# Seven block products in place of eight in the gate and up projections of a two-layer encoder

## The diff under test

Only the FFNs change, with what leads into and out of them.

**Blocks.** The gate and up matrices are taken in column pairs of 256 hidden features (`DP` = 11 pairs `dp`; `kind` 0 is gate, 1 is up). For a pair, the weights are a 2 x 2 matrix of blocks (halves of the 1024 features, halves of the 256 columns) and the activations another (halves of the features, halves of the tokens, 320 each). The four output blocks come from seven block products `j` = 0 to 6. Four of them use sums of weight blocks (`sums`, 128 x 512 elements each, DVE) and four use differences of activation blocks (`diff`, 128 x 1280 elements, made once an FFN by DVE; high part by ACT, low part by DVE). One product is 4 k-tiles x 3 = 12 matmuls of 320 tokens.

**Partial results.** Products accumulate in three PSUM banks of each kind. ACT copies a bank away (a snapshot, `f_snap`, 128 x 320) after j = 0, 1, 2 and 4, and PE goes on adding to the same bank in j = 2, 3, 4 and 6, each of which waits for a snapshot. DVE adds the pieces.

**Ring.** Weight operands, high and low, lie in a ring of seven. When PE has finished operand q, ACT makes the high part of operand q + 7 and DVE the low part, both 128 x 512. POOL no longer makes low parts of FFN weights; it makes all eight low parts of the activations.

**Down.** The down projection is done in six sets, of 2 hidden tiles first and 4 in each later one, all eight output tiles in every set, placed between the pairs (`ffn_order`).

**Transfers.** A pair is one transfer of 1 MB, two output tiles of a down set one of 512 KB (256 KB in the first set), in two slots. A slot is free when the low part of the last operand in it is done (`space`).

**Code.** The loops of the FFNs are gone; every instruction is written out. `xnat` and the small table moved to other buffers.

Its core (pe is TensorE, sp SyncE; each engine has its own `pair_step` and `down_step`; the functions stand in the order SP, POOL, ACT, DVE, PE):

```diff
+    FIRST = (0, 5, 1, 3, 2, 4, 6)
+    X_OF = (0, 3, 4, 2, 5, 1, 6)
+    S_OF = {1: 0, 2: 1, 3: 3, 4: 2}
+    S_COUNT = (1, 3, 2, 4)
+    CYCLE = 4 * RING + KD
+    OPS = 2 * RING + CYCLE * (SETS - 1) + KD
...
+def ffn_order(pair_step, down_step):
+    for j in FIRST:
+        for kind in range(2):
+            pair_step(kind, 0, j)
+    for g in range(SETS):
+        if g < SETS - 1:
+            for j in range(RING):
+                pair_step(0, 2 * g + 1, j)
+        for d in range(KD):
+            down_step(g, d)
+        if g < SETS - 1:
+            for kind, dp in ((1, 2 * g + 1), (0, 2 * g + 2), (1, 2 * g + 2)):
+                for j in range(RING):
+                    pair_step(kind, dp, j)
...
+        def space(load):
+            if load >= 2:
+                sp.wait_ge(f_lo, OPS * f + last_use[load - 2] + 1)
...
+        def pair_step(kind, dp, j):
+            load = load_pair(kind, dp)
+            if j == 0 and load >= skip:
+                space(load)
+                sp.dma_start(raw2[:, load % 2, :].rearrange("p (k c) -> p k c", c=2 * P),
...
+    def x_low_blocks(base):
+        for k in range(KD):
+            pool.wait_ge(xh_ready, base + k + 1)
+            pool.wait_ge(x_ready, base + k + 1)
+            nc.gpsimd.tensor_tensor(x_block(xbl, k), x_res(k), x_block(xbh, k).bitcast(F32),
+                                    ALU.subtract).then_inc(xl_ready, 1)
...
+    def high(f, q):
+        a, x, j = operand[q]
+        if a == 2:
...
+        else:
+            act.wait_ge(f_raw[load_pair(a, x) % 2], raw_count(f, load_pair(a, x)))
+        if q >= RING:
...
+            act.wait_ge(mm_done[(q - 3) // 2], (a_out + A_OUT if f == 1 else b_out + B_OUT) + 1)
+        nc.scalar.activation(high_of(q)[:, 0:tiles_of(q), :], weights_of(q), ACT.Copy).then_inc(f_hi, 1)
+    def high_diff(f, i):
+        act.wait_ge(t_done, 4 * f + i + 1)
+        nc.scalar.activation(xbh[:, 3 + i, :, :], tt[:, i, :, :], ACT.Copy).then_inc(th_ready, 1)
...
+    def ffn(f, finish):
+        def pair_step(kind, dp, j):
...
+            act.wait_ge(f_mm, OPS * f + q + 1)
+            if j == 0:
...
+                nc.scalar.activation(c[:, 0, :], acc(kind, 0), ACT.Copy).then_inc(f_snap, 1)
+            elif j == 1:
+                nc.scalar.activation(c[:, 3, :], acc(kind, 1), ACT.Copy).then_inc(f_snap, 1)
+            elif j == 2:
+                nc.scalar.activation(c[:, 1, :], acc(kind, 0), ACT.Copy).then_inc(f_snap, 1)
+            elif j == 4:
+                nc.scalar.activation(c[:, 2, :], acc(kind, 0), ACT.Copy).then_inc(f_snap, 1)
+            elif j == 6 and kind == 0:
...
+                nc.scalar.activation(sil[:, 2, :], acc(0, 0), ACT.Silu).then_inc(f_c21, 1)
...
+                nc.scalar.activation(sil[:, 0:2, :], c[:, 0:2, :], ACT.Silu).then_inc(silu_done, 1)
...
+                nc.scalar.activation(sil[:, 3, :], c[:, 3, :], ACT.Silu).then_inc(silu_done, 1)
+            elif j == 6:
...
+                nc.scalar.activation(c[:, 2, :], acc(1, 0), ACT.Copy).then_inc(f_c21, 1)
+            high(f, q + RING)
+            if q in (0, 1):
+                high_diff(f, q + 2)
+            if j == 0 and q:
+                late_h(q - 1)
+            if j == 6 and kind and dp == DP - 1:
+                high_h(f, dp)
...
+    def sums(f, kind, dp):
+        load = load_pair(kind, dp)
...
+        a11, a21, a12, a22 = (quarter_of(load, h, c) for h, c in ((0, 0), (0, 1), (1, 0), (1, 1)))
+        s1, s2, s3, s4 = (sum_of(kind, dp, i) for i in range(4))
+        dve.wait_ge(f_raw[load % 2], raw_count(f, load))
...
+            dve.wait_ge(f_lo, OPS * f + op_pair(kind, dp, 0) - 2)
+        nc.vector.tensor_tensor(s1, a21, a22, ALU.add).then_inc(f_s, 1)
+        nc.vector.tensor_tensor(s3, a11, a21, ALU.subtract).then_inc(f_s, 1)
...
+        nc.vector.tensor_tensor(s2, s1, a11, ALU.subtract).then_inc(f_s, 1)
...
+        nc.vector.tensor_tensor(s4, a12, s2, ALU.subtract).then_inc(f_s, 1)
+    def low(f, q):
+        dve.wait_ge(f_hi, OPS * f + q + 1)
+        k = tiles_of(q)
+        nc.vector.tensor_tensor(low_of(q)[:, 0:k, :], weights_of(q), high_of(q)[:, 0:k, :].bitcast(F32),
+                                ALU.subtract).then_inc(f_lo, 1)
+    def diff(f, base, i):
+        lo, hi = xres[:, 0:KH, :], xres[:, KH:KD, :]
+        b11, b12, b21, b22 = (x[:, :, TH * c:TH * (c + 1)] for x in (lo, hi) for c in range(2))
+        dve.wait_ge(x_ready, base + (KD if i else KH))
...
+        x, y = ((b12, b11), (b22, tt[:, 0, :, :]), (b22, b12), (b21, tt[:, 1, :, :]))[i]
+        nc.vector.tensor_tensor(tt[:, i, :, :], x, y, ALU.subtract).then_inc(t_done, 1)
+    def low_diff(f, i):
+        dve.wait_ge(th_ready, 4 * f + i + 1)
+        nc.vector.tensor_tensor(xbl[:, 3 + i, :, :], tt[:, i, :, :], xbh[:, 3 + i, :, :].bitcast(F32),
+                                ALU.subtract).then_inc(tl_ready, 1)
...
+    def ffn(f, base):
+        def pair_step(kind, dp, j):
...
+            dve.wait_ge(f_mm, OPS * f + q + 1)
+            if j == (2 if dp == 0 else 3):
...
+            if j == 4:
+                dve.wait_ge(f_snap, snap_no(f, kind, dp, 3))
+                nc.vector.tensor_tensor(c[:, 3, :], c[:, 2, :], c[:, 3, :], ALU.add).then_inc(f_c22, 1)
+            if j == 5:
+                dve.wait_ge(f_snap, snap_no(f, kind, dp, 0))
+                nc.vector.tensor_tensor(c[:, 0, :], acc(kind, 2), c[:, 0, :], ALU.add).then_inc(f_c11, 1)
+            if j == 6 and kind:
...
+                nc.vector.scalar_tensor_tensor(out=hf, in0=sil, scalar=0.5, in1=c, op0=ALU.mult,
+                                               op1=ALU.mult).then_inc(h_done, 1)
+            next_operand(q)
+            if q == 0:
+                diff(f, base, 2)
+                low_diff(f, 1)
+            if q == 1:
+                diff(f, base, 3)
+                low_diff(f, 2)
+            if q == 2:
+                low_diff(f, 3)
+            if j == 0 and q:
+                late_h(q - 1)
+            if j == 6 and kind and dp == DP - 1:
+                low_h(dp)
+        def next_operand(q):
+            if q + RING < OPS:
+                a, x, j = operand[q + RING]
+                if a < 2 and x and j == 0:
+                    sums(f, a, x)
+                low(f, q + RING)
...
+        def down_step(g, d):
+            q = op_down(g, d)
+            z, L, n = xres[:, d, :], NORM_OF[f], KD * (SETS * f + g) + d
...
+            nc.vector.scalar_tensor_tensor(out=two(z), in0=two(z), scalar=ALPHA if g == 0 else 1.0,
+                                           in1=ps[:, b:b + 2, 0:TH], op0=ALU.mult, op1=ALU.add).then_inc(f_dn, 1)
+            next_operand(q)
+            if g == SETS - 1:
...
+                dve.wait_ge(sq_done, L * KD + d + 1)
...
+                    sums(f + 1, d - 3, 0)
+                if f == 1 and d == KD - 2:
+                    for q in range(3):
+                        low(f + 1, q)
+        diff(f, base, 0)
+        low(f, 3)
+        low(f, 4)
+        low_diff(f, 0)
+        diff(f, base, 1)
+        low(f, 5)
+        low(f, 6)
+        ffn_order(pair_step, down_step)
...
+    def ffn(f, base):
+        def pair_step(kind, dp, j):
...
+            starts = j in (0, 1, 5)
+            pe.wait_ge(f_lo, OPS * f + q + 1)
+            if j == 0 and no >= 2:
+                pe.wait_ge(f_c21, no - 1)
+                if kind == 0 and dp % 2 == 0 and dp:
+                    pe.wait_ge(f_dn, KD * (SETS * f + dp // 2))
+            if j == 1 and no >= 2:
+                pe.wait_ge(f_c12, no - 1)
+            if j == 5 and no >= 2:
+                pe.wait_ge(f_c11, no - 1)
+            if j in (2, 3, 4, 6):
+                pe.wait_ge(f_snap, snap_no(f, kind, dp, {2: 0, 3: 1, 4: 2, 6: 3}[j]))
+            if dp == 0 and x >= 3:
+                pe.wait_ge(tl_ready, 4 * f + x - 2)
+            if dp == 0 and j in (0, 5):
+                k0 = base + (KH if j == 5 else 0)
+                for k in range(KH):
+                    pe.wait_ge(xh_ready, k0 + k + 1)
+                    for w in (wh_, wl_):
+                        nc.tensor.matmul(ps[:, bank, 0:TH], w[:, k, :], xbh[:, x, k, :], start=k == 0 and w is wh_,
+                                         stop=False)
+                for k in range(KH):
+                    pe.wait_ge(xl_ready, k0 + k + 1)
+                    mm = nc.tensor.matmul(ps[:, bank, 0:TH], wh_[:, k, :], xbl[:, x, k, :], start=False,
+                                          stop=k == KH - 1)
+            else:
+                for k in range(KH):
+                    for i, (w, xb) in enumerate(((wh_, xbh), (wh_, xbl), (wl_, xbh))):
+                        mm = nc.tensor.matmul(ps[:, bank, 0:TH], w[:, k, :], xb[:, x, k, :],
+                                              start=starts and k == 0 and i == 0, stop=k == KH - 1 and i == 2,
...
+        def down_waits(g, d):
+            n = KD * (SETS * f + g) + d
+            pe.wait_ge(f_lo, OPS * f + op_down(g, d) + 1)
+            if n >= 2:
```

(58 more changed lines are left out.)

481 lines of the change are left out of this document (312 added, 169 removed).

## The computation

```python
def swiglu(x, wg, wu, wd):
    return (jax.nn.silu(x @ wg) * (x @ wu)) @ wd
def half_ffn_block(x, wg, wu, wd, g, b):
    return layer_norm(ALPHA * x + 0.5 * swiglu(x, wg, wu, wd), g, b)
# for each of 2 layers: half_ffn_block; mixer (attention) + layer_norm; half_ffn_block
# wg, wu: 1024 x 2816, wd: 2816 x 1024, all float32
```

## Baseline

| | us |
|---|---|
| median of 3 runs (lowest, highest) | 2862.89 (2861.72, 2863.83) |
| the profiled execution | 2861.53 |
| its span in the profile | 2859.8 |
| PE busy in the span | 2715.3 (95%) |
| DVE, ACT, POOL busy | 988.4, 808.9, 970.3 (35%, 28%, 34%) |

### One profiled run, no edit

How to read it: one execution, slowest core, us unless ns; L and a number is a source line. 1 busy time by engine, 2 the same in 40 slices (tenths; PEclk the granted TensorE clock), 3 DMA queues, 4 the chain that set the end, 5 groups by cost and what they waited for, 6 DMA issues and landing times.

```text
span 2859.8 us, 47712 instructions
## 1 busy us (share of the span) xinstructions
PE 2715.3 (95%) x18872; PEld 2566.0 (90%) x18872; DVE 988.4 (35%) x1579; ACT 808.9 (28%) x1285; POOL 970.3 (34%) x632
## 2 busy tenths in 40 slices
PE   5999999999888999999999999999987899999998
PEld 5999999899556899999989999997774699999997
DVE  2120224311655622022442212253865563211234
ACT  1221222322642422122232212223245523211222
POOL 2333333332411433333333333333146333333331
PEclk8999999999999999999999999998999999999998
DMA  9222222132475122222212222221130622222221
GB/s 150 80 81 67 73 76 79 52 107 77 157 250 190 57 75 82 66 73 76 79 52 73 87 68 73 85 63 49 47 97 6 153 59 59 73 81 66 74 83 57
DMA packets 396199, 239.63 MB, mean 84 GB/s; under 512 B 14433, under 2 KB 371025, under 8 KB 396113
## 3 DMA queue, kind: packets, MB, share of 16 engines
q1 hardware_dynamic: 396112, 238.48, 29.4%
HBM read 223.46 MB, written 14.98 MB: 83 GB/s over the span
## 4 chain that ended last, share of the span: by engine, by line
PE 87%; issue 3%; POOL 3%; DMA 3%; ACT 2%; DVE 2%; SPq 0%; ACTq 0%; DVEq 0%; POOLq 0%
PE ps L1268 75%; PE ps L1278 3%; DMA raw<-in_ffn_w_gate 1%; PE ps L1372 1%; PE ps L1385 1%; POOL wl L548 1%; PE ps L1415 1%; PE ps L1336 1%; PE ps L1362 1%; PE ps L1445 1%; PE ps L1429 1%; DVE big L937 1%; PE ps L1466 0%; POOL big L608 0%; ACT wh L690 0%
## 5 line engine op out<-in xcount | busy, mean ns | idle before, releaser
L548 POOL TENSOR_TENSOR wl<-raw,wh 128x1024 fp32r<-128x1024 f32 (+1 forms) x296 | 775.9, 2622 | 1570.8 <-ACT wh L690 1570.8
L1268 PE MATMUL ps<-xh,wh 128*128 128x320 f32 x3488 | 794.6, 309 | 31.6 <-POOL wl L548 31.1
L1268 PE MATMUL ps<-xl,wh 128*128 128x320 f32 x3488 | 792.6, 308 | 0.0
L1268 PE MATMUL ps<-xh,wl 128*128 128x320 f32 x3488 | 792.5, 308 | 0.0
L690 ACT ACTIVATE wh<-raw 128x1024 fp32r<-128x1024 f32 (+1 forms) x298 | 335.6, 1126 | 1072.2 <-PE ps L1268 967.8
L1268 PEld LDWEIGHTS ps<-xh,wh 128*128 128x128 f32 x3488 | 583.7, 188 | 34.2 <-issue 33.6
L1268 PEld LDWEIGHTS ps<-xl,wh 128*128 128x128 f32 x3488 | 584.3, 188 | 0.0
L1268 PEld LDWEIGHTS ps<-xh,wl 128*128 128x128 f32 x3488 | 584.2, 188 | 0.0
L908 DVE SCALAR_TENSOR_TENSOR big<-big,ps 128x640 f32<-128x640 f32 x88 | 72.3, 822 | 876.8 <-PE ps L1268 853.6
L1268 PE MATMUL ps<-hl,wh 128*128 128x320 f32 x1408 | 319.5, 308 | 0.0
L1268 PE MATMUL ps<-hh,wh 128*128 128x320 f32 x1408 | 319.5, 308 | 0.0
(11 more groups left out here) (226 smaller groups left out, 2159.2 us busy)
## 6 DMA issues: line engine op xcount, KB each, us to landing
raw<-in_ffn_w_gate SPq DMA_DIRECT2D x88, 512.0 KB, 3.8
raw<-in_ffn_w_up SPq DMA_DIRECT2D x88, 512.0 KB, 3.8
raw<-in_ffn_w_down SPq DMA_DIRECT2D x64, 704.0 KB, 4.4
a_kc<-in_cache_a_k SPq DMA_DIRECT2D x16, 1024.0 KB, 5.7
a_vc<-in_cache_a_v SPq DMA_DIRECT2D x16, 1024.0 KB, 5.2
raw<-in_a_w_in SPq DMA_DIRECT2D x24, 512.0 KB, 3.7
raw<-in_b_w_in SPq DMA_DIRECT2D x16, 512.0 KB, 3.8
skewed<-big SPq DMA_DIRECT2D x1, 5248.0 KB, 54.6
```

The lines of the kernel that those rows point to most:

```text
L548: nc.gpsimd.tensor_tensor(wl[s][:, 0:kt, :], raw[s][:, 0:kt, :], wh[s][:, 0:kt, :].bitcast(F32), ALU.subtract).then_inc(w_lo[s], 1)
L1268: mm = nc.tensor.matmul(ps[:, 2 * s + c, 0:TH], w[:, k, :], x[:, k, TH * c:TH * (c + 1)], start=k == 0 and j == 0, stop=k == kt - 1 and j ...
```

## A guess before measuring

PE was taken as the bound, 146.75 ns a matmul in the FFNs; -155.0 + 57.9 + 18.0 + 11.3 + 0.9 = -66.9 us on the profiled 2861.5, plus 1.4 for the median, gave 2796, range 2738 to 2850.

## On the chip

The kernel now needs 2.6% less time.

The changed kernel takes 2789.19 us (median of 4 runs, 2785.80 to 2789.51) where the kernel before takes 2862.30 (4 runs, 2861.36 to 2863.83): ratio 0.9741, interval 0.9725 to 0.9758. The forecast was 2796, the range 2738 to 2850. The profiled execution took 2789.12 with a span of 2786.9.

What follows compares the result with a forecast made beforehand.

Steps and rivals of the forecast that it cites:

- Removed work: All four FFNs: 264 matmuls fewer in each, at 146.75 ns a matmul, 155.0 us less.
- Start of FFN 1 to 3: PE waits for an ACT snapshot behind DVE/ACT handovers, then half clock and a load: +19.3 us each, 57.9 for three.
- Seams: First and last down sets of each FFN: PE waits for DVE, plus a table load; 4.5 us each, +18.0.
- the silu table: Inside each FFN: one load of this table now lies ahead of snapshots, costing 0.5 us.
- FFN 0: Its start: load 2 behind the 5.2 MB table lets PE go on at 77.7 with 120 matmuls done; +11.3 us.
- Norms and ends: Norms ahead of FFN 1, 2 and 3 gain 0.9 each, DVE finishes FFN 1 3.6 late; together +0.9 us.
- Each sign that the prediction named: 1056 fewer matmuls, 147 ns pace, gaps at FFN starts and in first and last down sets, FFN 0 transfer wait near 77.
- the gap at the seventh operand: In each of FFN 1 to 3, PE idle some 10 us, ended by an ACT snapshot, with half clock after it.
- most of the start is hidden: Rival: FFN 1 to 3 start as before, only seams and FFN 0 cost; -125 us, 2738; chance 0.15.
- Snapshots bite a little: Rival: each of 88 pairs loses 0.4 us at snapshots, 35 us more, 2831; chance 0.18.
- Slower than before: Rival: PE stands at each pair's snapshot waits; gain gone at 0.76 us a pair, 2902 at 1.2; chance 0.08.
- The instruction stream: Rival: written-out FFN code starves PE by 5%, 85 us, so nothing is gained, 2881; chance 0.04.

Runs made afterwards that it cites:

- Experiments 1 and 2: Against the changed kernel: the first delays high and low parts of differences 2 and 3, 2785.44 us; the second also delays high parts 14 to 18, 2774.33 us.
- experiment 2: Changed kernel with high and low parts of differences 2 and 3 made later, and high parts 14 to 18 after the snapshot of operand 11; 2774.33 us.
- experiment 8: Changed kernel with DVE's four weight sums in the down sets made one at a time, the fourth made third; 2779.70 us.
- Experiment 3: Changed kernel with the 5.2 MB table store cut into 16 pieces that go out behind the weight loads of FFN 0; 2772.17 us.
- experiment 6: Changed kernel with ACT's second snapshot of each product made in 20 pieces of 16 columns instead of one copy; 2823.26 us.

## Looking back

### Why the prediction was right, step by step

The sum was -66.9, the span fell by 72.9.

- **Removed work, -155.0.** 1056 matmuls fewer, and 336 in 49.28 us: 146.67 ns for 146.75. Right; the small difference over the 11616 that stay is another 0.9.
- **Start of FFN 1 to 3, +57.9.** PE has done 240 matmuls (35.2 us) at T0 + 58.0, 58.2 and 58.3, where by the same count it had at 40.6, 40.6 and 40.5: +17.4, 17.6 and 17.8, 52.8 in all. The mechanism is the one walked through: three meetings with POOL, the handover of differences 2 and 3, the snapshot of j = 1 behind it, half clock, then the load of pair 1. The size was off by 5 us in the three: the gap of FFN 1 was 7.6 instead of 10, as PE's operands 4 and 5 ended 0.9 us later than I had them and the walk was 1.5 us quicker. Experiments 1 and 2 show that both ends, ACT's queue and the load, belong to it: neither edit gives the term back alone.
- **Seams, +18.0.** PE's waits there are 6.9 in five places (`DVE xres`) and 5.7 in four (the last set). By stretches, what an FFN takes beyond its matmuls and its start is 3.5, 4.2, 5.4 and 3.7, together 16.8. The first down set (2.3 predicted, 1.55 to 1.84 idle) was shown by experiment 8, the last set (1.7 predicted, 1.43 idle) by its row in the chain alone. No wait is seen for the silu table, which I had at 0.5. What makes the 5.4 of FFN 2 is half clock behind the wait in its first down set, which wasn't in the sum.
- **FFN 0, +11.3.** Operand 10 at 77.63, predicted 77.7: +0.6 and 72 matmuls, 11.2. Experiment 3 removes it. That it is so near is in part luck: the table was issued 2.3 us later than before (18.21), where I had 3.6.
- **Norms and ends, +0.9.** Measured -0.5 before FFN 1, +0.8 and +0.4 at the ends of FFN 1 and 2, +2.0 in mixer B, -0.3 in the tail: +2.4, of the size of the spread.

With these, -155.0 - 0.9 + 52.8 + 16.8 + 11.2 + 2.4 = -72.7. Nearly all of what the sum lacked is the start. Each sign that the prediction named was seen, the gap at the seventh operand with 7.6 to 7.9 us in place of 10.

The rivals: "most of the start is hidden" is wrong, the start cost 53. "Snapshots bite a little" is wrong for this kernel (336 matmuls without a gap), but the margin is small: in experiment 6, with 1.2 us more in one snapshot of each pair, 34 us are lost, the price that this rival had. "Slower than before" needs 0.76 us in each of 88 pairs; that run had 0.39 in the mean and was still faster than the kernel before, so no run here reaches it. "The instruction stream" is wrong: 2.02 MB were fetched and no long piece shows a slower pace.

### What to carry to other kernels

When products are traded for additions on other engines, price the steady state first by latency, not by busy shares: the changed kernel has no gap there with VectorE at 63%, and 1.2 us more in one snapshot of each pair cost 34 of the 73 us. Then walk the start and the seams instruction by instruction, since that is where nearly all of the loss was. Keep an engine's queue free of instructions that wait for something far away: each time a high part that waited for a load or a sum stood ahead of a snapshot that didn't, PE waited for both. Moving some of them gave 0 to 5 us an FFN (experiments 1 and 2). All edits together, with the table's store and the spread sums, gave 53 us (2789.2 to 2735.9). And look under a view's threshold before you say that a place has cover.

### What the runs showed of the chip that I had not expected

- Small ScalarE copies overlap: pieces of 40 columns, 227 ns each in the mean of the group of 7, start some 85 ns after one another (7 in 0.75 us). Number times duration, 8 x 0.227 = 1.8 us, is twice what the 8 pieces took.
- The granted clock fell to 0.50 behind idle times of 4.43 and 4.50 us (0.265 us a matmul), was 0.59 and 0.69 in the first 2 us behind 4.46 and 4.20, and stayed 1.00 behind 3.14 us (14 matmuls in 2 us). But it was 0.64 behind the 1.82 us of experiment 2, and in the changed kernel 48 matmuls behind an idle time of 1.84 us took longer than their like in FFN 1 (7.28):

```profile
1483.95 8.81 PE ps L1700 x48
```

  So the length of the idle time alone doesn't settle it; what does, these runs don't tell. Each such stretch cost 1.5 to 2.8 us more than the idle time itself.
- 16 pieces of 328 KB between the weight loads landed in 6.1 us each in the median. One load of 1 MB beside them took 11.0 us, but TensorE shows no new wait there, where the one store of 5.2 MB took 54 us and held a load of 1 MB for 20.
